# Regrouping the matmuls that multiply probabilities by V: pair by pair of keys, instead of strip by strip

## The chip, the cores and the metric

The kernel runs on one core of one Trainium2 chip. The metric is device time in microseconds (us) from one execution; a kernel's figure is the median of its runs. A profiled execution gives the trace from which all rows here are read.

## The reference, cut to what matters

One layer of a streaming encoder is computed for 512 prompt frames and for 8 sample streams of 16 frames each (640 columns together). RMSNorm and one input projection yield u, z_a, q, k, v, z_b and two gates; branch A is an S5 state-space scan with a GLU, branch B is windowed attention with 16 query heads, 2 key/value heads and head size 64; both are projected, gated, summed, projected once more and added to x. The part that the change touches is the last line of the two attentions, the product of the probabilities with the values:

```python
def _band_attention(q, k, v, rel_table, sinks):          # prompt: 8 chunks of 64 queries, 192 keys each
    ...
    p = _sink_softmax(s, sinks)
    o = jnp.einsum('bnhgqs,bnshd->bnqhgd', p.astype(vb.dtype), vb)

def _cached_attention(q, k, v, cache_k, cache_v, rel_table, sinks):   # sample: 16 queries, 128 + 16 keys
    ...
    p = _sink_softmax(s, sinks)
    o = jnp.einsum('bhgqs,bshd->bqhgd', p.astype(vv.dtype), vv)
```

## The kernel before, in words

The work of TensorE (PE) is a row of 102 weight units. A unit is a 2048 x 128 slice of a weight matrix times the 640 activation columns. For accuracy each fp32 operand is split into a high and a low part, so `k_tile` (L419 to L428) issues six matmuls of 320 columns, w_hi·hi, w_hi·lo and w_lo·hi over two halves of the columns. A unit of the input projection is 96 such matmuls (line L424). GpSimd (POOL) makes the low part of the weights, ScalarE (ACT) the high part, SyncE (SP) loads them; VectorE (DVE) takes the result out of PSUM.

Units 34 to 65 (the gates) run in a loop over 8 chunks c (L602), four units each. Between two units PE does small work of the S5 output and of the attention. Its order is written out by hand, and each engine executes its own list in order; semaphores alone tie the lists together:

- unit 1, then `y_unit` (S5 output, L575 and L576) and `scores` of the first kv head (L582);
- unit 2, then `turn` (transposes of the probabilities, L589 and L590) and `scores` of the second kv head;
- unit 3, then `weigh(4)` (L596), `turn`, and the sample scores (L621);
- unit 4, then the sample's transposes (L630, L631), `weigh(5)` (L596), and the sample's own weighting (L641).

`weigh` multiplies V by the transposed probabilities. The 192 keys of a chunk lie in two tiles: 128 keys in `Vm`/`PTm` and 64 keys in `Vt`/`PTt`; the sample has 128 keys in `Vsm`/`PTsm` and 16 in `Vst`/`PTst`. The even heads (`par` 0) go to PSUM partitions 0 to 63 and the odd heads (`par` 1) to partitions 64 to 127, so each matmul uses 64 of the 128 columns of the array; the main keys fill all 128 rows, the tail keys 64 (or 16). The matmul of the main keys opens an accumulation (`start`), that of the tail keys closes it (`stop`). These operands are plain fp32, and each such matmul shows as two LDWEIGHTS and two MATMUL records in the trace. An earlier stage uses the array in the same way: the products of u with the S5 input matrices (L556 to L562) also write 64 columns each, all with 128 rows, in the order strip 0 twice, strip 1 twice.

Only the last matmul of a group signals `pv_done`, on which the gating by `zbt` on DVE waits (`gate_o`, L1471).

After the eighth chunk PE goes on to the GLU units, whose first k-tiles wait one by one for `g_lo` (L1478), made by DVE behind the `gate_o` of `weigh(5)`.

Of the kernel before, what the change touches and what calls it, by code (L numbers as in the profile page):

```python
# [27 lines left out]
P = 128  # L28
# [52 lines left out]
def build(nc, xT, gain, wts, cst, onehot, rel_tab, sinks, sinks_s, a_re, a_im, log_dt, b_re, b_im, c_re, c_im,  # L81
# [20 lines left out]
    def at(name, off, shape, dt=F32):  # L102
        return nc.alloc_sbuf_tensor_at(name, shape, dt, offset=SBUF0 + 4 * off)
# [40 lines left out]
    Vm = at("Vm", M + 480, [P, HD])  # L144
    Vt = at("Vt", M + 544, [HD, HD])
    PTm = at("PTm", M + 608, [P, 512])
    PTt = at("PTt", M + 1120, [HD, 512])
    Qs = at("Qs", M + 1632, [HD, 16, ST])
    Ks = at("Ks", M + 1888, [HD, 2, SKEYS])
    Vsm = at("Vsm", M + 2176, [P, P])  # L150
    Vst = at("Vst", M + 2304, [ST, P])
# [27 lines left out]
    PTsm = at("PTsm", E + 2048 - 128, [P, 256])  # L179
    PTst = at("PTst", E + 2048 + 128, [ST, 256])  # L180
# [41 lines left out]
    with ctx:  # L222
# [3 lines left out]
        ps = ctx.enter_context(nc.psum_tensor("ps", [P, 8, 512], F32))  # L226
# [51 lines left out]
        def acc(p):  # L278
            return ps[:, 2 * p:2 * p + 2, 0:HALF]
# [138 lines left out]
        def _(pe):  # L418
            def k_tile(outs, p, k, k0, nk, act_tiles):  # L419
                c = (k0 + k) * P  # L420
                hi, lo = act_tiles
                for w, act in ((w_hi, hi), (w_hi, lo), (w_lo, hi)):
                    for h in range(2):
                        last = nc.tensor.matmul(outs[:, h, :], w[p][:, c:c + P],  # L424
                                                act[k][:, h * HALF:(h + 1) * HALF],
                                                start=(k == 0 and w is w_hi and act is hi),
                                                stop=(k == nk - 1 and w is w_lo))
                return last  # L428
# [9 lines left out]
            def in_unit(n, p, before=None, whole=True):  # L438
                if whole:
                    pe.wait_ge(w_split, n + 1)  # L440
                pe.wait_ge(acc_free, n - 1)
                product(acc(p), p, 0, KT, x_tiles, before).then_inc(proj_done, 1)
# [14 lines left out]
            for k in range(KT):  # L457
                for p in range(2):
# [5 lines left out]
                    last = k_tile(acc(p), p, k, 0, KT, x_tiles)  # L464
# [84 lines left out]
            for b in range(8):  # L549
# [6 lines left out]
                for j in range(4):  # L556
                    for g2 in range(2):
                        for ri in range(2):
                            col = (2 * (j % 2) + ri) * NCH
                            last = nc.tensor.matmul(ps[64 * g2:64 * g2 + 64, 4 + 2 * (b % 2) + j // 2, col:col + NCH],  # L560
                                                    Bst[b // 2 % 2][:, 4 * (b % 2) + j, ri, 64 * g2:64 * g2 + 64],
                                                    U[:, 2 * (4 * b + j) + g2, :], start=True, stop=True)  # L562
# [7 lines left out]
            def y_unit(c):  # L570
                pe.wait_ge(y_loaded, 272 * c + 272)
                pe.wait_ge(h_staged, 64 * c + 64)
                for g in range(8):
                    out = ps[:, 6 + g % 2, (g // 2) * NCH:(g // 2 + 1) * NCH]
                    nc.tensor.matmul(out, Mst[:, g, :], Ust[:, g, :], start=True, stop=False)  # L575
                    last = nc.tensor.matmul(out, Cst[:, g, :], Hst[:, g, :], start=False, stop=True)  # L576
                last.then_inc(y_done, 1)

            def scores(c, kv):
                pe.wait_ge(qk_loaded, 64 * c + 32 * kv + 32)  # L580
                for j in range(4):
                    last = nc.tensor.matmul(ps[:, 4 + j // 2, (j % 2) * BAND:(j % 2 + 1) * BAND],  # L582
                                            Qp[:, 2 * j:2 * j + 2, :].rearrange("p a q -> p (a q)"), Kb[:],
                                            start=True, stop=True)
                last.then_inc(scored, 1)

            def turn():
                for j in range(4):
                    nc.tensor.transpose(ps[:, 6, j * P:(j + 1) * P], Sb[:, j, 0:P], ident[:])  # L589
                    last = nc.tensor.transpose(ps[0:64, 7, j * P:(j + 1) * P], Sb[:, j, P:BAND], ident[:])  # L590
                last.then_inc(turned, 1)

            def weigh(bank):
                for keys, pt in ((Vm, PTm), (Vt, PTt)):
                    for par in range(2):
                        last = nc.tensor.matmul(  # L596
                            ps[64 * par:64 * par + 64, bank, 0:256].rearrange("p (j q) -> p j q", j=4), keys[:],
                            pt[:].rearrange("k (j a q) -> k j a q", j=4, a=2)[:, :, par, :],
                            start=keys is Vm, stop=keys is Vt)
                last.then_inc(pv_done, 1)  # L600

            with pe.Fori(0, 8) as c:  # L602
                n = U_G + 4 * c
                in_unit(n, 0)
                y_unit(c)
                pe.wait_ge(o_copied, 3 * c + 1)
                scores(c, 0)
                in_unit(n + 1, 1)
                pe.wait_ge(gelu_done, c + 1)
                pe.wait_ge(probs, 3 * c + 1)  # L610
                turn()
                scores(c, 1)
                in_unit(n + 2, 0)
                pe.wait_ge(pt_copied, 3 * c + 1)
                pe.wait_ge(probs, 3 * c + 2)
                pe.wait_ge(vb_loaded, 64 * c + 32)
                weigh(4)
                turn()
                pe.wait_ge(smp_loaded, 80 * c + 80)
                for kv in range(2):  # L620
                    last = nc.tensor.matmul(ps[:, 5, kv * SKEYS:(kv + 1) * SKEYS],  # L621
                                            Qs[:, 8 * kv:8 * kv + 8, :].rearrange("p a q -> p (a q)"),
                                            Ks[:, kv, :], start=True, stop=True)
                last.then_inc(scored, 1)
                in_unit(n + 3, 1)
                pe.wait_ge(pt_copied, 3 * c + 2)
                pe.wait_ge(probs, 3 * c + 3)
                smp = Sb[:].rearrange("p j s -> p (j s)")
                for kv in range(2):
                    nc.tensor.transpose(ps[:, 6, kv * P:(kv + 1) * P], smp[:, kv * SKEYS:kv * SKEYS + P], ident[:])  # L630
                    last = nc.tensor.transpose(ps[0:ST, 7, kv * P:(kv + 1) * P],  # L631
                                               smp[:, kv * SKEYS + P:(kv + 1) * SKEYS], ident[:])
                last.then_inc(turned, 1)
                pe.wait_ge(vb_loaded, 64 * c + 64)
                weigh(5)
                pe.wait_ge(o_copied, 3 * c + 2)
                pe.wait_ge(pt_copied, 3 * c + 3)
                for kv in range(2):
                    for keys, pt in ((Vsm, PTsm), (Vst, PTst)):
                        for par in range(2):  # L640
                            last = nc.tensor.matmul(  # L641
                                ps[64 * par:64 * par + 64, 4, kv * 64:kv * 64 + 64].rearrange("p (j q) -> p j q", j=4),
                                keys[:, 64 * kv:64 * kv + 64],
                                pt[:, kv * P:(kv + 1) * P].rearrange("k (j a q) -> k j a q", j=4, a=2)[:, :, par, :],
                                start=keys is Vsm, stop=keys is Vst)
                last.then_inc(pv_done, 1)

            def glu_unit(n, p, first=False):
# [1005 lines left out]
```

## Time and profile before

| | us |
|---|---|
| median of 3 runs (lowest to highest) | 1678.48 (1676.86 to 1678.74) |
| profiled execution, its own time | 1676.86 |
| span of the profiled execution | 1675.1 |
| PE busy (matmul) in that span | 1606.0 (96%) |
| PE weight loads busy | 1570.5 (94%) |
| DVE busy | 680.1 (41%) |
| ACT busy | 462.8 (28%) |
| POOL busy | 492.3 (29%) |

The profile splits the busy time by engine and cuts the span into 40 slices. PE is at nine tenths or more in nearly all of them; the thinner slices are the first two (loading and preparing) and two at 80% and 60% between 209 and 293 us (the norms of q and k). The ends of matmuls are modelled, so what a group of matmuls costs is read from the starts of what follows, not from the busy time. Three more parts of the profile are used below: the chain of waits, which follows the work that ended last back to the start; the timeline; and the waits of one engine.

### The profile page before, as it was taken

Reading aid. Unit: us, or ns where it says so; the run is one execution under the profiler, and the core shown is the slowest. Engines: PE = TensorE matmul, PEld = TensorE weight load, DVE = VectorE, ACT = ScalarE, POOL = GpSimd, SP = SyncE. Lnnn points to the kernel's source line nnn. Section 1 sums busy time; section 2 is a strip of 40 time slices with the busy share of each in tenths; the row PEclk is TensorE's granted clock in tenths of the full one; section 3 lists DMA queues with packets and bytes.
Section 4 is the critical chain, followed back from the end, with each engine's and each line's share of the span. In section 5 each row is a group of like instructions: output and inputs, shape, how many; then the busy total and the mean of one; then the engine's idle time right before and its main releaser. Section 6 shows DMA issues by size and latency. Waiting matters only on the chain.

```text
span 1675.1 us, 27579 instructions
## 1 busy us (share of the span) xinstructions
PE 1606.0 (96%) x11119; PEld 1570.5 (94%) x11119; DVE 680.1 (41%) x1039; ACT 462.8 (28%) x560; POOL 492.3 (29%) x120
## 2 busy tenths in 40 slices
PE   7899986999999899999999999999999999899999
PEld 7899975999999899999999999998999999899999
DVE  7788864761688413213132131326721111600000
ACT  7311220221111134434344343335411111311110
POOL 4322312322332232222232322322433333333331
PEclk9999987999999899999999999999999999999999
DMA  7543339233322344445445454454343333233331
GB/s 257 136 144 122 115 123 161 83 115 124 118 99 91 115 126 114 137 118 127 124 118 135 121 129 116 123 171 164 120 139 122 122 122 122 79 120 120 121 122 39
DMA packets 162256, 208.33 MB, mean 124 GB/s; under 512 B 106354, under 2 KB 123554, under 8 KB 148516
## 3 DMA queue, kind: packets, MB, share of 16 engines
q1 hardware_dynamic: 45392, 123.82, 22.7%
q10 hardware_dynamic: 116820, 83.89, 19.0%
q8 instruction: 32, 0.52, 0.1%
q14 instruction: 12, 0.10, 0.0%
HBM read 162.27 MB, written 42.77 MB: 122 GB/s over the span
## 4 chain that ended last, share of the span: by engine, by line
PE 78%; DVE 13%; issue 4%; ACTq 3%; ACT 2%; DVEq 0%; DMA 0%; SPq 0%
PE ps L424 70%; DVE rc L1136 3%; DVE pt L1136 2%; ACTq L696 2%; DVE H L1136 2%; PE ps L582 1%; PE ps L596 1%; PE ps L576 1%; PE ps L575 1%; DVE ssum L1127 1%; DVE sq L1144 1%; PE ps L446 1%; DVE sq L1136 1%; DVE g_lo L1478 1%; DVE mix_lo L1545 1%
## 5 line engine op out<-in xcount | busy, mean ns | idle before, releaser
L391 POOL TENSOR_TENSOR w_lo<-raw,w_hi 128x2048 fp32r<-128x2048 f32 (+1 forms) x111 | 490.3, 4419 | 1157.0 <-ACT w_hi L693 1157.0
L424 PE MATMUL ps<-x_hi,w_hi 128*128 128x320 f32 x2112 | 492.7, 315 | 34.8 <-DVE E L1319 17.7
L424 PE MATMUL ps<-x_lo,w_hi 128*128 128x320 f32 x2112 | 484.7, 311 | 0.0
L424 PE MATMUL ps<-x_hi,w_lo 128*128 128x320 f32 x2112 | 484.1, 311 | 0.0
L693 ACT ACTIVATE w_hi<-raw 128x2048 fp32r<-128x2048 f32 (+1 forms) x111 | 196.8, 1776 | 787.7 <-PE ps L424 573.2
L424 PEld LDWEIGHTS ps<-x_hi,w_hi 128*128 128x128 f32 x2112 | 356.3, 190 | 40.6 <-DVE E L1319 18.7
L424 PEld LDWEIGHTS ps<-x_lo,w_hi 128*128 128x128 f32 x2112 | 356.8, 190 | 0.0
L424 PEld LDWEIGHTS ps<-x_hi,w_lo 128*128 128x128 f32 x2112 | 356.2, 189 | 0.0
L1319 DVE TENSOR_TENSOR E<-ps,rinv 128x640 f32<-128x640 f32 x58 | 47.6, 824 | 343.4 <-PE ps L424 328.7
L693 ACT ACT_TABLE_LOAD x76 | 97.5, 1283 | 115.2 <-issue 89.4
L424 PE MATMUL ps<-mix_hi,w_hi 128*128 128x320 f32 x512 | 118.0, 312 | 5.5 <-DVE mix_lo L1545 5.5
L424 PE MATMUL ps<-mix_lo,w_hi 128*128 128x320 f32 x512 | 117.5, 311 | 0.0
L424 PE MATMUL ps<-mix_hi,w_lo 128*128 128x320 f32 x512 | 117.3, 311 | 0.0
L1566 DVE TENSOR_TENSOR E<-ps,E 128x640 f32<-128x640 f32 x16 | 13.2, 824 | 203.4 <-PE ps L424 203.4
L424 PEld LDWEIGHTS ps<-mix_hi,w_hi 128*128 128x128 f32 x512 | 86.1, 189 | 6.2 <-DVE mix_lo L1545 6.2
L424 PEld LDWEIGHTS ps<-mix_lo,w_hi 128*128 128x128 f32 x512 | 86.5, 189 | 0.0
L424 PEld LDWEIGHTS ps<-mix_hi,w_lo 128*128 128x128 f32 x512 | 86.4, 189 | 0.0
L693 ACT ACTIVATE E<-E 128x640 f32<-128x640 f32 x57 | 41.8, 736 | 140.5 <-DVE E L1319 110.4
L1136 DVE TENSOR_TENSOR E<-ps,E 128x640 f32<-128x640 f32 x16 | 13.2, 824 | 165.0 <-PE ps L424 165.0
L424 PE MATMUL ps<-brb_hi,w_hi 128*128 128x320 f32 x256 | 58.4, 309 | 0.0
L424 PE MATMUL ps<-bra_hi,w_hi 128*128 128x320 f32 x256 | 58.4, 309 | 0.0
L424 PE MATMUL ps<-brb_lo,w_hi 128*128 128x320 f32 x256 | 58.3, 309 | 0.0
(200 smaller groups left out, 1699.8 us busy)
## 6 DMA issues: line engine op xcount, KB each, us to landing
raw<-in_wts SPq DMA_DIRECT2D x99, 1024.0 KB, 4.8
g_scr<-E ACTq DMA_DIRECT2D x32, 320.0 KB, 2.2
E<-g_scr ACTq DMA_DIRECT2D x32, 320.0 KB, 3.1
x_raw<-in_xT SPq DMA_DIRECT2D x16, 320.0 KB, 8.1
z_scr<-E ACTq DMA_DIRECT2D x16, 320.0 KB, 2.2
E<-in_xT ACTq DMA_DIRECT2D x16, 320.0 KB, 2.9
out_yT<-E ACTq DMA_DIRECT2D x16, 320.0 KB, 2.2
c_scr<-powers ACTq DMA_DIRECT2D x16, 256.0 KB, 4.0
```

Of the source, the lines that this page charges most:

```text
L391: return nc.gpsimd.tensor_tensor(w_lo[p][:, cols], raw[p][:, cols], w_hi[p][:, cols].bitcast(F32), ALU.subtract)
L424: last = nc.tensor.matmul(outs[:, h, :], w[p][:, c:c + P], act[k][:, h * HALF:(h + 1) * HALF], start=(k == 0 and w is w_hi and act is hi), ...
L446: last = nc.tensor.matmul(ps[:, bank + h, 0:HALF], weights[:], src[:, h * HALF:(h + 1) * HALF], start=True, stop=True)
L575: nc.tensor.matmul(out, Mst[:, g, :], Ust[:, g, :], start=True, stop=False)
L576: last = nc.tensor.matmul(out, Cst[:, g, :], Hst[:, g, :], start=False, stop=True)
L582: last = nc.tensor.matmul(ps[:, 4 + j // 2, (j % 2) * BAND:(j % 2 + 1) * BAND], Qp[:, 2 * j:2 * j + 2, :].rearrange("p a q -> p (a q)"), K ...
L596: last = nc.tensor.matmul(ps[64 * par:64 * par + 64, bank, 0:256].rearrange("p (j q) -> p j q", j=4), keys[:], pt[:].rearrange("k (j a q) ...
L693: return nc.scalar.activation(out, in_, func, **kw)
L696: act.dma_start(out, src).then_inc(s, 16)
L1127: ins = v.tensor_tensor(ssum[:], ssum[:], sq[k % 2][:], ALU.add)
L1136: st.inc(v.tensor_tensor(out, a, b, op))
L1319: v.tensor_tensor(halves(Eb[p][:]), acc(p), halves(rinv[:]), ALU.mult).then_inc(acc_free, 1)
```

## The change

The same matmuls with the same operands are issued in another order. Before, both strips (`par` 0 and 1) of the main keys came first and both strips of the tail keys after; now the main and the tail matmul of one strip come one behind the other, then those of the other strip. The semaphore is still raised by the last one.

```diff
             def weigh(bank):
-                for keys, pt in ((Vm, PTm), (Vt, PTt)):
-                    for par in range(2):
-                        last = nc.tensor.matmul(
-                            ps[64 * par:64 * par + 64, bank, 0:256].rearrange("p (j q) -> p j q", j=4), keys[:],
-                            pt[:].rearrange("k (j a q) -> k j a q", j=4, a=2)[:, :, par, :],
-                            start=keys is Vm, stop=keys is Vt)
+                for par in range(2):
+                    out = ps[64 * par:64 * par + 64, bank, 0:256].rearrange("p (j q) -> p j q", j=4)
+                    nc.tensor.matmul(out, Vm[:], PTm[:].rearrange("k (j a q) -> k j a q", j=4, a=2)[:, :, par, :],
+                                     start=True, stop=False)
+                    last = nc.tensor.matmul(out, Vt[:],
+                                            PTt[:].rearrange("k (j a q) -> k j a q", j=4, a=2)[:, :, par, :],
+                                            start=False, stop=True)
                 last.then_inc(pv_done, 1)
...
                 for kv in range(2):
-                    for keys, pt in ((Vsm, PTsm), (Vst, PTst)):
-                        for par in range(2):
-                            last = nc.tensor.matmul(
-                                ps[64 * par:64 * par + 64, 4, kv * 64:kv * 64 + 64].rearrange("p (j q) -> p j q", j=4),
-                                keys[:, 64 * kv:64 * kv + 64],
-                                pt[:, kv * P:(kv + 1) * P].rearrange("k (j a q) -> k j a q", j=4, a=2)[:, :, par, :],
-                                start=keys is Vsm, stop=keys is Vst)
+                    for par in range(2):
+                        out = ps[64 * par:64 * par + 64, 4, kv * 64:kv * 64 + 64].rearrange("p (j q) -> p j q", j=4)
+                        nc.tensor.matmul(out, Vsm[:, 64 * kv:64 * kv + 64],
+                                         PTsm[:, kv * P:(kv + 1) * P].rearrange("k (j a q) -> k j a q", j=4, a=2)[:, :, par, :],
+                                         start=True, stop=False)
+                        last = nc.tensor.matmul(out, Vst[:, 64 * kv:64 * kv + 64],
+                                                PTst[:, kv * P:(kv + 1) * P].rearrange("k (j a q) -> k j a q", j=4, a=2)[:, :, par, :],
+                                                start=False, stop=True)
                 last.then_inc(pv_done, 1)
```

On PE, in the loop over the chunks, `weigh(4)` with what follows it (`Vm` and `PTm` are the main keys and their probabilities, `Vt` and `PTt` the tail), before:

```order
L596 MATMUL ps<-PTm,Vm 64x256 x2
L596 MATMUL ps<-PTt,Vt 64x256 x2
L589 MATMUL ps<-ident,Sb 128x128
L590 MATMUL ps<-ident,Sb 64x128
```

and with the change:

```order
L596 MATMUL ps<-PTm,Vm 64x256
L598 MATMUL ps<-PTt,Vt 64x256
L596 MATMUL ps<-PTm,Vm 64x256
L598 MATMUL ps<-PTt,Vt 64x256
L589 MATMUL ps<-ident,Sb 128x128
L590 MATMUL ps<-ident,Sb 64x128
```

Four matmuls stay four; main and tail keys now alternate twice where they changed over once. Nothing else moves around them.

On PE at the end of a chunk, `weigh(5)` and the sample's weighting (`Vsm`, `PTsm` main, `Vst`, `PTst` tail), before:

```order
L596 MATMUL ps<-PTm,Vm 64x256 x2
L596 MATMUL ps<-PTt,Vt 64x256 x2
L641 MATMUL ps<-PTsm,Vsm 64x64 x2
L641 MATMUL ps<-PTst,Vst 64x64 x2
L641 MATMUL ps<-PTsm,Vsm 64x64 x2
L641 MATMUL ps<-PTst,Vst 64x64 x2
```

and with the change:

```order
L596 MATMUL ps<-PTm,Vm 64x256
L598 MATMUL ps<-PTt,Vt 64x256
L596 MATMUL ps<-PTm,Vm 64x256
L598 MATMUL ps<-PTt,Vt 64x256
L642 MATMUL ps<-PTsm,Vsm 64x64
L645 MATMUL ps<-PTst,Vst 64x64
L642 MATMUL ps<-PTsm,Vsm 64x64
L645 MATMUL ps<-PTst,Vst 64x64
L642 MATMUL ps<-PTsm,Vsm 64x64
L645 MATMUL ps<-PTst,Vst 64x64
L642 MATMUL ps<-PTsm,Vsm 64x64
L645 MATMUL ps<-PTst,Vst 64x64
```

Here twelve matmuls stay twelve, and the runs of two of a kind have become runs of one.

## Rows read from the trace of the kernel before

**Rows 1.** Busy time by windows: one whole chunk, then later stretches

```profile
core 0: us, PE busy (x) PEld busy (x) DVE busy (x) ACT busy (x) POOL busy (x), PEclk, DMA share, GB/s
...
683.40:752.80 69.40, 69.34 (x490) 66.70 (x489) 18.98 (x34) 27.79 (x42) 18.51 (x5) 1.00 0.48 124
...
1150.00:1163.00 13.00, 10.10 (x68) 7.80 (x65) 12.72 (x12) 12.97 (x11) 1.91 (x1) 1.00 0.59 209
...
1438.00:1448.00 10.00, 6.47 (x42) 5.76 (x40) 9.23 (x9) 10.00 (x15) 3.73 (x1) 1.00 0.20 66
1448.00:1455.00 7.00, 5.03 (x19) 5.03 (x20) 7.00 (x9) 0.58 (x1) 1.23 (x1) 0.51 0.44 150
```

**Rows 2.** Waits of PE, 565 to 1165 us: total, times, longest

```profile
PE ps L424 <- DVE E L1319: 7.8, 1, 7.8
PE ps L424 <- DVE g_lo L1478: 2.9, 8, 0.9
```

**Rows 3.** Chain that ended last, chunk 2: start us, us, what

```profile
683.42 1.34 PE ps L582 x8
...
715.09 1.16 PE ps L596 x8
...
732.67 1.16 PE ps L596 x8
733.89 1.12 PE ps L641 x16
735.01 14.28 PE ps L424 x96
```

**Rows 4.** Timeline of PE, 715 to 717.2 us: start, length, instruction

```profile
715.02 0.65 PE L596 MATMUL ps<-PTm,Vm 128*64 128x256 f32 x4
715.60 0.65 PE L596 MATMUL ps<-PTt,Vt 64*64 64x256 f32 x4
716.18 0.33 PE L589 MATMUL ps<-ident,Sb 128*128 128x128 f32 x1
...
717.00 0.27 PE L590 MATMUL ps<-ident,Sb 128*64 128x128 f32 x1
717.21 0.76 PE L621 MATMUL ps<-Ks,Qs 64*128 64x144 f32 x4
```

**Rows 5.** Timeline of PE, only what starts or runs in 715.0 to 715.1 us

```profile
715.02 0.44 PE L596 MATMUL ps<-PTm,Vm 128*64 128x256 f32 x2
```

**Rows 6.** Chain that ended last, S5 input products of an earlier stage

```profile
376.43 2.46 PE ps L560 x64
```

**Rows 7.** Timeline of PE before the scores, 682.9 to 684.8 us

```profile
682.81 0.39 PE L575 MATMUL ps<-Ust,Mst 128*128 128x80 f32 x2
683.03 0.39 PE L576 MATMUL ps<-Hst,Cst 128*128 128x80 f32 x2
683.25 1.51 PE L582 MATMUL ps<-Kb,Qp 65*128 65x192 f32 x8
```

**Rows 8.** Timeline of DVE, 731 to 736 us

```profile
733.34 0.40 DVE L1464 COPY PTst<-ps 16x256 f32<-16x256 f32 x1
734.03 0.42 DVE L1471 TENSOR_TENSOR Ob<-ps,zbt 128x256 f32<-128x256 f32 x1 [0.29 <-PE ps L596]
```

**Rows 9.** Timeline of all engines, end of the last chunk, 1149.5 to 1152 us

```profile
1149.58 0.65 PE L596 MATMUL ps<-PTt,Vt 64*64 64x256 f32 x4
1150.16 0.34 PE L641 MATMUL ps<-PTsm,Vsm 128*64 128x64 f32 x4
1150.28 0.42 DVE L1471 TENSOR_TENSOR Ob<-ps,zbt 128x256 f32<-128x256 f32 x1 [0.43 <-PE ps L596]
1150.42 0.33 PE L641 MATMUL ps<-PTst,Vst 16*64 16x64 f32 x4
1150.62 5.40 DVE L1478 TENSOR_TENSOR g_lo<-G,g_hi 128x640 fp32r<-128x640 f32 x4
...
1150.95 0.33 PE L641 MATMUL ps<-PTst,Vst 16*64 16x64 f32 x4
```

## The prediction

> **What bounds the kernel now.** I read the busy time by windows first. A chunk of the loop takes 69.40 us, and PE is busy in 69.34 of them [rows 1]; the next engine, ACT, is at 27.8. Then the waits of PE over the whole stage, 565 to 1165 us: one of 7.8 us ahead of the first unit, and eight of 2.9 us together behind the last chunk, all on `g_lo` [rows 2]. Between them PE waits for no other engine in this list. The chain of waits says the same: in a chunk it runs from one piece of PE to the next, and the pieces that the change touches are in it with their full length, 1.16 us for each `weigh` (twice a chunk) and 1.12 us for the sample's part [rows 3]. So a microsecond added to these pieces is a microsecond added to the kernel, unless it falls on one of the few places where PE waits anyway. There are 8 chunks, so 16 `weigh` and 8 sample parts.
>
> **How these pieces spend their time.** What matters is whether two matmuls run beside each other. In the narrow view of 715.0 to 715.1 us two MATMUL records of `PTm` start in the same hundredth of a microsecond, 715.02, and both are over within 0.44 [rows 5]: these are the two strips. All four records of `PTm` are over by the start of `PTt` at 715.60, so 0.58 us holds both strips, and the pair of `PTt` takes 0.58 again (to 716.18) [rows 4]. Were the four in sequence, they would need more: eight records of the scores, which use all columns and cannot overlap, take 1.34 us, 0.168 each for 192 columns [rows 3], so 0.223 for 256 and 0.89 for four. Two of them, one strip, would need 0.45. The slot of 0.58 is then one strip's work plus about 0.1, with the other strip free.
>
> That 0.1 is the second thing to see. A switch of form leaves a gap: the last transpose (128 rows) starts at 717.00, and the sample scores (64 rows) at 717.21, where a transpose of this kind takes 0.11 [rows 4]: 0.10 is lost. Where the form in the last column of the tile stays 128*128 or 65*128, pairs of records follow at 0.22, two times 0.11, also into the scores [rows 7]. So going from 128 to 64 rows costs the same 0.10 that a `PTm` to `PTt` step has. The Trainium skill has this as a rule (TensorEngine Tiling (Array Packing), Key Properties): changing the tiling mode, not just the tile, drains the engine. By that rule `PTm` (128*64) and `PTt` (64*64) could never run beside each other, and the sum below would stand as it is; the 0.10 agrees with it.
>
> **The change, part by part.**
>
> *`weigh`, 16 times.* Before: both strips of the main keys, switch, both strips of the tail keys, two slots. Now: main 0, tail 0, main 1, tail 1. Neighbours either share the strip, so cannot run beside each other, or (tail 0 and main 1) differ in rows, 64 against 128, which means a switch. I take four slots in a row. A slot without its partner is 0.01 shorter at most, as the partner starts within 0.01: 4 × 0.575 = 2.30 for 1.16, so +1.14. Over 16: +18.2 us. The unknown is the pair tail 0 and main 1, which the trace never shows as neighbours. Bounds: they share a slot fully, three slots, +0.57; or the switch costs 0.2 where it cost 0.1, for two more of them +0.2, so +1.34. I take +1.14, as the rows with a switch all show a full stop.
>
> *The sample's part, 8 times.* Four slots now: 1150.16, 1150.42, one not listed, 1150.95, so 0.26 each [rows 9], with main and tail (128*64 and 16*64) in turn and both strips in each. Afterwards eight slots: +4 × 0.255 = +1.02. Bounds: +0.26 if neighbours of unlike strip and form overlap (eight matmuls in five slots, since each tail can then go with the next main), and +1.4 with dearer switches. In the last chunk it is hidden (below), so 7 × 1.02 = +7.1 us.
>
> *What already waited.* In the chain of an ordinary chunk the sample's first product comes 1.22 behind the start of `weigh(5)` (732.67 to 733.89 [rows 3]) and is itself counted from after its first load; in the last chunk it follows the `PTt` records at 0.58 (1149.58 to 1150.16 [rows 9]), so two slots make 1.16. Between the two lies about 0.1: in the ordinary chunk it waits for the copy of `PTst` on DVE, which ends at 733.34 + 0.40 = 733.74 [rows 8]. With `weigh(5)` 1.14 longer that copy is over before. This gives back 7 × 0.11 = 0.8 us.
>
> *The last chunk.* `weigh(5)` releases `gate_o` at 1150.28, and behind it on DVE stand the `g_lo` tiles, from 1150.62, four in 5.40 [rows 9], on which the first GLU unit waits tile by tile [rows 2]. This shift of 1.14 passes through whole; it is in the 16 above. The sample's part of this chunk runs on PE while DVE makes the tiles: PE needs 0.89 us per tile (six matmuls at 14.28 / 96 = 0.149 [rows 3]) where DVE needs 1.35, so PE, at most 0.3 late for the first tile, has caught up by the second. Cost nothing. If DVE were faster here, up to 1.0 would show.
>
> *Queues behind.* No wait is added or moved. `gate_o` comes 1.1 later, then the copies of the next transposes; what PE needs of them is due after a whole unit, 14 us later. Units keep their length, and POOL, ACT and SP are paced by units.
>
> The sum: 18.2 + 7.1 − 0.8 = +24.5 us. The profiled execution took 1676.86, span 1675.1, so it would be 1701.4. It is the lowest of the three runs shown; their median is 1678.48, 1.6 above. On the median I predict **1703 us**.
>
> **The clock.** The granted clock is 1.00 through the chunks and at 1150 to 1163, and 0.51, so practically the lower level, 1.2 GHz, for 7 us from 1448, after ten microseconds with PE busy in only 6.5 [rows 1]. All of that is 25 us later now and may catch a lowered stretch that is shorter or longer; at half speed a stretch of 7 us costs 3.4, so I allow 3 either way. The same cause may lie behind the 1.9 us between the runs before.
>
> **Rivals.**
>
> *A: unlike neighbours overlap.* Tail 0 and main 1 use different columns, so the order alone would cost one slot per `weigh`. For it: the S5 products run in just such an order, strip 0 twice, strip 1 twice, and take 2.46 us for 64 records, 0.038 each [rows 6], where full-width records of the same 80 columns take 0.11 [rows 7]; so the order of strips by itself does not stop the overlap. The Trainium skill (TensorEngine Tiling (Array Packing), Key Properties) also says that different tiles can load weights and multiply in parallel. By this reading the sum would be 16 × 0.57 + 7 × 0.26 − 0.8 = +10.1, so 1688.6. Against it: there all have 128 rows, here the rows differ, and at each change of rows the trace shows the gap. Chance 0.09.
>
> *B: the lower clock reaches into the chunks.* Half the array now idles through 4.4 us of each chunk end. If PE's clock fell once per chunk as it did at 1448, that would be 8 × 3.4 = 27 us on top: about 1730. Against: PE never stops in it, and at 1150 to 1163, busy in 10.1 of 13, the clock stayed [rows 1]. Chance 0.03.
>
> *C: not slower.* The two strips don't in truth overlap (ends of matmuls are modelled, starts may be those of the queue), or PE has slack in the chunk that the list of waits does not name; the place is `weigh`, the price nothing, and it decides as soon as four matmuls take 1.16 us in any order. Then 1678, with a gain of at most the 0.8 above. For it speaks little: 0.89 us of serial work does not fit into 0.58, and 69.34 of 69.40 us are busy. Chance 0.04.
>
> **How the numbers follow.** The forecast: 0.84, with its own range 1698 to 1708: the slots and switches within 3, the clock within 3. A 0.09, B 0.03, C 0.04. A range of 1696 to 1708 leaves out A, B, C and the edges of the first, 2 in 10. What this kernel's measurement can tell from no change is about 0.2%, 3.4 us. Slower by more: the forecast, A and B, 0.95 after rounding down for the unforeseen; within 0.2%: 0.03; faster: 0.02.
>
> **What the changed profile would show.** The chunk goes from 69.40 to about 72.7 us, PE still busy throughout. In the timeline the records of a `weigh` come as four groups of two, 0.57 apart, none starting with another in the same hundredth; the sample's part as eight groups 0.25 apart. If main 1 starts with tail 0, A is right, and a chunk is 70.8. If the records come in four groups but the chunk stays at 69.4, C. PEclk under 1.00 between 614 and 1170 is B. The last chunk's `g_lo` tiles start 1.1 later relative to its transposes. I am wrong in the sum if single-strip slots are not near 0.57 and 0.25.

## The result, and the profile after

| | before | after |
|---|---|---|
| median (lowest to highest), 4 runs each | 1678.61 (1676.86 to 1679.47) | 1705.24 (1702.49 to 1707.63) |
| span of the profiled execution | 1675.1 | 1702.3 |

The changed kernel is slower: ratio 1.0165, 95% interval 1.014 to 1.019. That is +26.6 us on the medians; 1703 was forecast, with 1696 to 1708 as the range. Over all 25 executions of the changed kernel on record the median is 1704.77; three of them lie apart, at 1714.88 to 1715.58, and what is different in them is open, as no trace of them was kept.

First the head of the page of the changed kernel, its span and busy times:

```profile
span 1702.3 us, 27579 instructions
PE 1634.4 (96%) x11119; PEld 1586.4 (93%) x11119; DVE 683.2 (40%) x1039; ACT 462.5 (27%) x560; POOL 493.2 (29%) x120
```

The instructions are the same in number. PE is busy for 28 us more and its weight loads for 16 us more. The added busy time is not added work: a record that stands alone counts in full, where two beside each other count once.

The timeline of PE in the third unit's gap of chunk 2, changed kernel (start, length, instruction, as in [rows 4]):

```profile
719.16 0.65 PE L596 MATMUL ps<-PTm,Vm 128*64 128x256 f32 x2
719.74 0.64 PE L598 MATMUL ps<-PTt,Vt 64*64 64x256 f32 x2
720.31 0.65 PE L596 MATMUL ps<-PTm,Vm 128*64 128x256 f32 x2
720.89 0.64 PE L598 MATMUL ps<-PTt,Vt 64*64 64x256 f32 x2
721.46 0.33 PE L589 MATMUL ps<-ident,Sb 128*128 128x128 f32 x1
```

Four slots of 0.575 us stand where [rows 4] has two of 0.58. In the narrow view of 719.2 to 719.3 us, which answers to [rows 5], there is now one record where there were two:

```profile
719.16 0.43 PE L596 MATMUL ps<-PTm,Vm 128*64 128x256 f32 x1
```

The sample's part at the end of the first chunk in the same way, with the first weight unit of the next chunk behind it:

```profile
666.10 0.33 PE L642 MATMUL ps<-PTsm,Vsm 128*64 128x64 f32 x2
666.36 0.32 PE L645 MATMUL ps<-PTst,Vst 16*64 16x64 f32 x2
...
667.63 0.33 PE L642 MATMUL ps<-PTsm,Vsm 128*64 128x64 f32 x2
667.89 0.32 PE L645 MATMUL ps<-PTst,Vst 16*64 16x64 f32 x2
668.15 0.56 PE L424 MATMUL ps<-x_hi,w_hi 128*128 128x320 f32 x2
...
670.07 0.73 PE L424 MATMUL ps<-x_lo,w_hi 128*128 128x320 f32 x2
670.60 0.73 PE L424 MATMUL ps<-x_hi,w_lo 128*128 128x320 f32 x2
```

Eight slots fill 666.10 to 668.15, 0.256 each, as forecast. The last two rows show what was not: the records of the unit behind it lengthen from the usual 0.46 to 0.73. The windows around this place, and around the same place one chunk later (us, busy and count of PE, PEld, DVE, ACT, POOL, then the granted clock, DMA share, GB/s):

```profile
664.00:668.20 4.20, 4.20 (x25) 2.13 (x23) 1.37 (x4) 0.87 (x1) 0.00 (x0) 1.00 0.10 23
668.20:672.10 3.90, 3.90 (x17) 3.90 (x17) 0.29 (x1) 3.06 (x3) 2.78 (x1) 0.56 0.05 11
672.10:681.00 8.90, 8.90 (x63) 8.90 (x62) 0.00 (x0) 1.28 (x1) 1.81 (x1) 1.00 0.92 225
...
742.30:746.00 3.70, 3.70 (x26) 3.70 (x27) 0.29 (x1) 3.04 (x3) 2.61 (x1) 1.00 0.04 9
```

Behind the stretch of `weigh(5)` and the sample's part the granted clock drops to its lower level, 1.2 GHz, for most of 3.9 us (the mean of the 3.9 us is 0.56); a chunk later, behind the same work, it stays at 1.00. What a drop costs is read from the chain of waits, in the first unit of each chunk and in the starts of the scores:

```profile
613.49 1.34 PE ps L582 x8
...
668.22 15.81 PE ps L424 x96
687.56 1.34 PE ps L582 x8
...
742.29 14.28 PE ps L424 x96
760.10 1.34 PE ps L582 x8
...
814.83 15.81 PE ps L424 x96
834.17 1.34 PE ps L582 x8
```

A unit with a drop takes 15.81 us instead of 14.28, 1.53 more. The chunks take 687.56 − 613.49 = 74.07 with the drop, and 760.10 − 687.56 = 72.54 without. Of the seven chunk periods three have it, in the chunks from 613, 760 and 907 us.

So the 27.2 us between the two spans are made up as follows:

| part | us | how it is read |
|---|---|---|
| ahead of the first scores | −0.5 | 613.99 to 613.49 |
| seven chunks, slots | +22.0 | 7 × (72.54 − 69.40) |
| seven chunks, clock | +4.6 | 3 × 1.53 |
| last chunk, scores to first `g_lo` | +2.3 | 50.80 to 53.06 |
| from there to the end | −1.1 | 524.5 to 523.4 |

Of the last row 0.9 lies in the last units: in the chain their stretch takes 220.69 us (from 1478.11) for 221.57 (from 1449.97), and the lowered stretch around their start is the shorter one, with a mean of 0.83 from 1476 to 1486 where [rows 1] has 0.51 over 7 us.

The last chunk, all engines, to be held against [rows 9]:

```profile
1178.51 0.33 PE L642 MATMUL ps<-PTsm,Vsm 128*64 128x64 f32 x2
1178.61 0.42 DVE L1473 TENSOR_TENSOR Ob<-ps,zbt 128x256 f32<-128x256 f32 x1 [1.55 <-PE ps L598]
...
1178.95 5.11 DVE L1480 TENSOR_TENSOR g_lo<-G,g_hi 128x640 fp32r<-128x640 f32 x4
...
1180.30 0.32 PE L645 MATMUL ps<-PTst,Vst 16*64 16x64 f32 x2
1180.55 0.87 PE L424 MATMUL ps<-g_hi,w_hi 128*128 128x320 f32 x2
```

DVE waits 1.55 for PE where it waited 0.43, and the `g_lo` tiles follow the gating as before. From the scores of this chunk to `g_lo` it is 53.06 us (1125.89 to 1178.95) for 50.80, two times 1.13. The sample's part runs beside the first tiles. PE's waits on `g_lo` have shrunk, which is the cover used up:

```profile
PE ps L424 <- DVE g_lo L1480: 1.0, 4, 0.4
```

It was eight waits with 2.9 us in [rows 2].

### The profile page after: what moved, and what is told of

Its sections match the earlier page's. It is cut to its first block, busy times and chain, and to the rows that moved or that the text cites. A ratio compares the mean times of both kernels' runs of the same rounds, so it can differ in the third digit from the quotient of the medians.

```text
span 1702.3 us, 27579 instructions
## 1 busy us (share of the span) xinstructions
PE 1634.4 (96%) x11119; PEld 1586.4 (93%) x11119; DVE 683.2 (40%) x1039; ACT 462.5 (27%) x560; POOL 493.2 (29%) x120
## 4 chain that ended last, share of the span: by engine, by line
PE 76%; DVE 14%; issue 4%; ACTq 3%; ACT 2%; DVEq 0%; DMA 0%; SPq 0%
PE ps L424 67%; DVE rc L1138 3%; DVE pt L1138 3%; ACTq L698 2%; DVE H L1138 2%; PE ps L582 1%; PE ps L596 1%; PE ps L598 1%; DVE powers L1138 1%; PE ps L576 1%; PE ps L575 1%; DVE ssum L1129 1%; DVE sq L1146 1%; PE ps L446 1%; ACTq L777 1%
## 5 line engine op out<-in xcount | busy, mean ns | idle before, releaser
L424 PE MATMUL ps<-brb_hi,w_lo 128*128 128x320 f32 x256 | 58.4, 309 | 0.0
L424 PE MATMUL ps<-bra_hi,w_lo 128*128 128x320 f32 x256 | 58.4, 309 | 0.0
```

Source lines behind the costliest of these rows:

```text
L424: last = nc.tensor.matmul(outs[:, h, :], w[p][:, c:c + P], act[k][:, h * HALF:(h + 1) * HALF], start=(k == 0 and w is w_hi and act is hi), ...
```

## The experiments

Each run is a kernel of its own, and its medians are compared with runs of the kernel before on the same chip. The chunk period is the distance between the scores (L582) of neighbouring chunks in the trace.

| run | median | before, same chip | difference | chunk period |
|---|---|---|---|---|
| weigh alone regrouped | 1693.38 | 1676.71 | +16.7 | 71.54 |
| sample's part alone regrouped | 1686.59 | 1676.71 | +9.9 | 70.39, one 71.91 |
| main 0, tail 1, tail 0, main 1 | 1683.94 | 1676.71 | +7.2 | 70.27 |
| strip 0 alone in weigh | 1676.94 | 1676.71 | +0.2 | 69.40 |
| regrouped, tails filled to 128 rows | 1672.38 | 1677.44 | −5.1 | 68.85 to 68.96 |
| order of before, tails filled | 1673.49 | 1677.44 | −4.0 | 68.89 |
| the same and two more edits | 1668.81 | 1677.44 | −8.6 | 68.15 to 68.34 |
| changed kernel again | 1703.48 | 1677.44 | +26.0 | 72.54, three 74.06 |
| end of chunk twice, both strips | 1693.69 | 1675.77 | +17.9 | 71.48 |
| end of chunk twice, strip 0 | 1693.80 | 1675.77 | +18.0 | 71.40, one 72.88 |

### One half of the change at a time

The first takes only the new `weigh`, the second only the new loop of the sample's part; the diffs are the two pieces of the change.

> Only weigh is regrouped (main, tail of strip 0, then of strip 1); the sample's part stays as before. Theory (a switch between 128 and 64 rows empties the array, and neighbours in one strip or of unlike rows never overlap): each weigh takes four slots of 0.57 us, 2.3 for 1.16, so the chunk is 69.40 + 2.28 - 0.11 = 71.6 us and the kernel +17.5 us, plus up to 1.5 us for each drop of the granted clock. Rival A (unlike strips overlap): three slots, 1.73, chunk 70.4, +8 us. Clock: the stretch of half-used array at the end of a chunk is 3.3 us here, where it is 4.3 in the changed kernel; if the length of that stretch is what makes the clock drop in every second chunk, fewer or no drops between 614 and 1160 us; if any change of the period does it, as many.

Measured: +16.7 us, ratio 1.0102 (1.0085 to 1.0119), chunk 71.54, where 71.6 was expected and 70.4 by rival A. No drop of the clock in the seven periods, one in the last chunk (from 1170.5 us). The chain of waits of this kernel in chunk 2:

```profile
735.41 0.57 PE ps L596 x2
735.98 0.57 PE ps L598 x2
736.56 0.57 PE ps L596 x2
737.13 0.57 PE ps L598 x2
737.71 1.05 PE ps L642 x16
```

The four slots stand next to a sample's part of 1.05 that now follows at once, without the waiting for `PTst`. What that gives back is read from the start of `weigh(5)` to the start of the next unit: 2.34 us in [rows 3] (732.67 to 735.01) and 3.35 here (735.41 to 738.76), so 1.01 more, where two more slots make 1.14 or 1.15. That is 0.13 given back, for the 0.11 of the sum.

> Only the sample's part is regrouped; weigh stays as before. Theory: eight slots of 0.256 us for four of 0.26, +1.0 per chunk, hidden in the last: chunk 70.4 us, kernel +7.1 us. The wait of the sample's part for the copy of PTst stays. Rival A: five slots, +0.26 per chunk, +1.8 us. The two halves together should make the 24.5 us of the sum without the clock. Clock: stretch of 3.2 us, as in the run with weigh alone.

Measured: +9.9 us, ratio 1.0069 (1.0051 to 1.0086). The chunk is 70.39, as expected, +0.99; one of seven has a drop and 71.91, and there is another in the last chunk. Slots alone make 6.9 us, for the 7.1 expected. The other 3 us are in part the clock: the span of its trace is 9.5 us longer than in the trace of the kernel before, of which 6.9 are slots and 1.5 the drop, 2.0 lie ahead of the first scores (615.99 for 613.99), which no run explains, and −0.9 behind the last chunk's. The runs of this kernel also lie far apart, 1686.05 to 1691.90. The two halves add up in the chunk: 2.14 + 0.99 = 3.13 us, 3.14 in the changed kernel. That the medians add up to the tenth as well, 16.7 + 9.9 = 26.6 us, is luck, given those 2.0 us.

### Which neighbours may overlap

```diff
-                for keys, pt in ((Vm, PTm), (Vt, PTt)):
-                    for par in range(2):
+                for k, (keys, pt, par) in enumerate(((Vm, PTm, 0), (Vt, PTt, 1), (Vt, PTt, 0), (Vm, PTm, 1))):
```

> weigh in the order main 0, tail 1, tail 0, main 1; the sample's part as before. Neighbours of unlike strip are here also of unlike rows (main 0 with tail 1, tail 0 with main 1), the two tails are of one form. Theory: tail 1 and tail 0 share a slot, each main stands alone: three slots, 1.73 us, chunk 69.40 + 1.14 - 0.11 = 70.4, kernel +8.5 us. Rival A (what counts is the strip alone): two slots, 1.16 us, chunk 69.4, no change. Rival (nothing overlaps unless the same weights are issued twice in a row): the tails would share a slot too, so this does not tell that one from the theory.

Measured: +7.2 us, ratio 1.0045 (1.0028 to 1.0062), chunk 70.27. Its timeline of PE:

```profile
714.48 0.65 PE L595 MATMUL ps<-PTm,Vm 128*64 128x256 f32 x2
715.06 0.65 PE L595 MATMUL ps<-PTt,Vt 64*64 64x256 f32 x4
715.63 0.65 PE L595 MATMUL ps<-PTm,Vm 128*64 128x256 f32 x2
```

Three slots: main 0 alone, both tails together, main 1 alone. Main 0 and tail 1 use different columns of the array and still do not overlap, and tail 0 and main 1 neither. Rival A falls with this. The chunk is 0.13 shorter than expected. In `weigh(5)` main 1 has the form of the sample's first matmul behind it, and the two overlap in part (in chunk 2 the sample's first record starts at 733.93, ahead of main 1's second record at 734.06); in `weigh(4)` the three slots are whole.

```diff
-                    for par in range(2):
+                    for par in range(1):
```

(in `weigh` alone)

> weigh leaves out the odd heads (strip 1): main 0, tail 0, two matmuls for four; everything else as before. Theory: the second strip costs nothing but its 0.006 us of start, so two slots stay two slots of 0.575: chunk 69.4, no change of the kernel (within 0.2 us). Rival C (the strips don't overlap and the records mislead): half the matmuls gone, 0.5 us per weigh less, -8 us.

Measured: +0.2 us, ratio 1.000 (0.999 to 1.0009), chunk 69.40. Two matmuls cost what four did:

```profile
783.33 0.65 PE L596 MATMUL ps<-PTm,Vm 128*64 128x256 f32 x2
783.90 0.64 PE L596 MATMUL ps<-PTt,Vt 64*64 64x256 f32 x2
784.48 0.33 PE L589 MATMUL ps<-ident,Sb 128*128 128x128 f32 x1
```

So the second strip was free before, and rival C falls.

### Taking the switch away

The tail tiles get 128 rows, those behind the keys filled with zeros once ahead of the loop, so that main and tail are both 128*64. The loads and copies still write the rows of the keys alone (these lines are left out of the diff).

```diff
-    Vt = at("Vt", M + 544, [HD, HD])
-    PTt = at("PTt", M + 1120, [HD, 512])
-    Vst = at("Vst", M + 2304, [ST, P])
-    PTst = at("PTst", E + 2048 + 128, [ST, 256])
+    Vt = at("Vt", M + 544, [P, HD])
+    PTt = at("PTt", M + 1120, [P, 512])
+    Vst = at("Vst", M + 2304, [P, P])
+    PTst = at("PTst", E + 2048 + 128, [P, 256])
...
+            for t in (Vt, PTt, Vst):
+                st.inc(v.memset(t[:], 0.0))
+            st.inc(v.memset(PTst[:], 0.0))
```

First on the changed order:

> The changed order in weigh and in the sample's part, with the tail tiles filled up with zero rows to 128, so that main and tail have one form, 128*64; the numbers computed stay the same. Theory (the switch of rows forbids the overlap, not the order of strips): no switch inside, so tail 0 runs beside main 1: weigh at most 3 slots of 0.48 and a gap, 1.55 for 2.30, and if PE takes main 1 ahead, 1.0 to 1.2. Chunk between 69.0 and 70.1 us where the changed kernel has 72.5; kernel -2 to +6 us against before. Rival (neighbours that add to the same strip in turn never overlap with the other strip, whatever their rows): four slots, only the gaps gone, weigh 1.95, sample's part 1.3 to 1.5, chunk about 71.3, kernel +14 us.

Measured: 1672.38, ratio 0.9966 (0.9954 to 0.9979), chunk 68.85 to 68.96. It is not only back at the kernel before but 5.1 us below it, outside the −2 to +6 expected, as the chunk is below the 69.0 that I had as its lower end. Seven chunks make −3.7 of it, and the spans of the two traces differ by 3.9. Its timeline of PE in chunk 2, and the narrow view of 714.2 to 714.4 us, the last row:

```profile
714.26 0.66 PE L597 MATMUL ps<-PTm,Vm 128*64 128x256 f32 x4
714.74 0.61 PE L599 MATMUL ps<-PTt,Vt 128*64 128x256 f32 x4
715.28 0.33 PE L590 MATMUL ps<-ident,Sb 128*128 128x128 f32 x1
...
714.26 0.44 PE L597 MATMUL ps<-PTm,Vm 128*64 128x256 f32 x2
```

The program has main 0, tail 0, main 1, tail 1. The trace has all four records of the mains ahead of the first record of a tail, the mains from 714.26 and the tails from 714.74: PE took main 1 ahead of tail 0. So the order of the hand-written list is not always the order on the array. The gap between them has gone as well: 0.48 to the tails, and 1.02 from the first record to the transposes, where it was 1.16. The rival of this run, that adding to one strip in turn stops the overlap, falls; it would have had four slots. With one form the order of the strips costs nothing, and with the two forms the grouped order of before has the fewest changes: the loss needs both, unlike rows and an order that alternates them.

> The order of before, tails filled up with zero rows to 128. Theory: the same two slots per weigh, without the gap of 0.1 between main and tail: weigh 1.06, sample's part without three or four gaps; chunk 69.40 - 0.1 - 0.3 to 0.4 = 68.9 to 69.0 us, kernel -3 to -4 us. weigh(5) gains nothing as the sample's part behind it waits for the copy of PTst on DVE. Rival (the gap belongs to the change of operands, not of rows): no change. Rival (128 rows for 16 cost time by themselves): slower than before.

Measured: 1673.49, ratio 0.9979 (0.9968 to 0.999), chunk 68.89, in the range expected. The two orders give the same chunk within 0.1 us, and the intervals of their ratios overlap, so the 1.1 us between their differences says nothing. All engines at the end of chunk 2:

```profile
732.41 0.65 PE L597 MATMUL ps<-PTm,Vm 128*64 128x256 f32 x4
...
732.89 0.60 PE L597 MATMUL ps<-PTt,Vt 128*64 128x256 f32 x4
733.15 0.40 DVE L1466 COPY PTst<-ps 16x256 f32<-16x256 f32 x1
...
733.70 0.34 PE L642 MATMUL ps<-PTsm,Vsm 128*64 128x64 f32 x4 [0.21 <-DVE PTst L1466]
733.83 0.32 PE L642 MATMUL ps<-PTst,Vst 128*64 128x64 f32 x4
```

The slots inside the sample's part have gone from 0.26 to 0.12 or 0.13. Half of each was the switch. And the wait for the copy of `PTst`, which before had to be worked out from the ends of records, is now named: 0.21 us.

### A version that beats both

Two more edits on the order of before with the tails filled: `Qs` and `Ks` filled to 128 rows in the same way, and the copy ahead of the last unit's evacuation on DVE.

```diff
+                copy_pt(c, 2, PTsm, PTst, ST, 256)
                 if not last:
                     g_evac(c, 3)
-                copy_pt(c, 2, PTsm, PTst, ST, 256)
```

> As the run before, and two more edits: Qs and Ks of the sample scores are filled up to 128 rows too (two switches per chunk less, -0.2 us), and DVE copies the sample's transposes before it takes the last unit out of PSUM, so that the sample's part need not wait (-0.2 us more). Chunk 68.5 us, kernel -6 to -7 us against before. If these waits and gaps were not on the path, as the run before.

Measured: 1668.81 for 1677.44, ratio 0.9949 (0.9932 to 0.9966), chunk mostly 68.15, so better than the 68.5 and the −6 to −7 us expected. Both edits came in one run, and what each is worth was not measured apart. Two rows of its chain of waits, the sample scores and the sample's part:

```profile
716.20 0.49 PE ps L622 x4
...
732.21 0.60 PE ps L642 x16
```

The sample scores took 0.68 or 0.69 with the switch to 64 rows (in the kernel before, the changed one and the two with filled tails), the sample's part 1.12 in [rows 3] and 0.69 with filled tails. It is the fastest kernel of this study, 8.6 us under the one before.

### The clock

> The changed kernel unchanged, once more. If the drops of the granted clock behind the half-used stretch are its own, they come again: some of the chunks at 74.1 us and the others at 72.5, with a drop of 3.4 us right behind the sample's part in each long one, though not in the same chunks. If they were an accident of that one run, all chunks at 72.5.

Measured: +26.0 us, ratio 1.0159 (1.0142 to 1.0176). Chunk periods 74.06, 72.56, 74.07, 72.54, 72.54, 74.04, 72.56: three drops again, not in the same chunks, and again one in the last chunk. They belong to the changed kernel. Some executions seem to lose more than these two traces show, whose mean granted clock is 0.983: of the four runs behind the median two had 0.983 and 0.984 and took 1702.49 and 1703.80 us, and two had 0.980 and took 1707.63 and 1706.69. Where in the kernel those lose it was not traced.

The next two give the stretch at the end of a chunk the same length with both strips in use, and with one. `weigh` has two more arguments for it, how often its loop over main and tail keys runs and how many strips it does; the second kernel has 1 for the last 2 here, and one strip in the sample's part, so it leaves out half of the work of this stretch:

```diff
-                weigh(5)
+                weigh(5, 2, 2)
...
-                for kv in range(2):
+                for kv in (0, 1, 0, 1):
```

> The order of before, but weigh(5) and the sample's part are each done twice at the end of a chunk (the second time opens its accumulation anew, so the same is computed): a stretch as long as in the changed kernel, 2 x 1.16 + 2 x 1.05 = 4.4 us, with as many switches, but both strips of the array in use. Chunk 69.40 + 1.16 - 0.11 + 1.05 = 71.5 us. If the clock fell in the changed kernel because half of the array idled, no drop behind the stretch here, all chunks at 71.5; if the length of the stretch with its gaps is what counts, drops in some of the seven chunks, those 1.5 us longer.

Measured: +17.9 us, ratio 1.0107, all seven periods 71.48 to 71.50. No drop.

> The same doubled stretch with strip 0 only (the odd heads are left out in weigh(5) and in the sample's part; weigh(4) is whole): the same length, 4.4 us, the same switches, half of the array idle, as in the changed kernel. Both theories expect drops of the granted clock in some chunks here; the pair of runs differs in the second strip alone. If neither of the two shows drops, the cause is in something else of the changed kernel, and stays open.

Measured: +18.0 us, ratio 1.0105, six periods of 71.40 and one of 72.88. The windows around that one, and behind the stretch of the same chunk of the kernel with both strips below it:

```profile
879.60:883.20 3.60, 3.60 (x21) 1.89 (x20) 1.06 (x3) 0.58 (x1) 0.00 (x0) 0.98 0.03 8
883.20:886.60 3.40, 3.40 (x14) 3.25 (x14) 0.29 (x1) 3.35 (x3) 2.00 (x1) 0.52 0.13 30
```

```profile
881.50:885.00 3.50, 3.50 (x30) 3.36 (x29) 0.29 (x1) 3.47 (x3) 1.90 (x1) 1.00 0.16 37
```

The second strip alone differs between the two, and there is one drop against none. That is one event, from one trace of each, and the medians of the two are equal, so a cause is not shown: neither that it is the idle strip nor that it is the length of the stretch. What is seen over all profiles: in the periods of the chunks six drops in two profiles of the changed kernel, one with the sample's part alone regrouped, one with strip 0 twice, and none in the other eight profiles, the kernel before among them. Behind the `weigh(5)` of the last chunk, where DVE paces PE, the two profiles of the changed kernel, both halves and the order main 0, tail 1, tail 0, main 1 have one drop more, and the other seven none.

## Why the prediction was right, and where it was not

**What bounds the kernel: right.** The chunk grew by what was added to PE, 3.14 us for 3.19 (2.28 + 1.02 − 0.11), and no other engine's wait took any of it. The 72.7 us that the prediction named for the chunk is 0.1 above its own terms (69.40 + 3.19 = 72.6); measured are 72.54 without a drop.

**Four slots per `weigh`: right in size.** 0.575 each in the trace after; by `weigh` alone 2.14 a chunk, for 2.28 − 0.11 = 2.17. Of a slot the prediction took 0.45 for the work of a strip and about 0.1 for the switch; without the switch it is 0.48.

**Eight slots in the sample's part: right.** +0.99 a chunk for +1.02.

**The wait for `PTst`: right.** It was used up in the run with `weigh` alone (0.13 given back for 0.11), and came back under its name when `weigh(5)` became shorter.

**The last chunk: right.** +2.26 to `g_lo` for 2.28, and the sample's part hidden: PE's waits on `g_lo` fell from 2.9 to 1.0 us instead. The clock also dropped there, from 1180.6 us, and PE had caught up with DVE all the same by 1186.

**The clock: wrong.** The step that failed is "the granted clock is 1.00 through the chunks", for which the sum allowed nothing and rival B had a chance of 0.03. In the trace after it falls in three of seven periods and costs 3 × 1.53 = 4.6 us. I had priced a drop at 3.4 us and taken it for all chunks or for none; it cost 1.5 us each time and came in some chunks only. By the sign that I had set for it, a granted clock under 1.00 between 614 and 1170 us, rival B came about. The argument from 1150 to 1163 us, that the clock stays while PE idles for 3 of 13 us, did not carry over. The 4.6 us are more than the whole difference between the 24.5 us summed and the 27.2 between the spans. The other parts took 1.9 back: −0.5 ahead of the first scores and −1.1 behind the last chunk, neither of them in the sum, and −0.3 in slots. The forecast of 1703 missed the median by 2.2 us, within its range. That the range held is in part luck: its 3 us for the clock were meant for the stretches after the chunks.

**The reason given for the four slots: right in the end, too narrow in its wording.** I wrote that neighbours of one strip cannot overlap and those of unlike rows mean a switch. Both hold for neighbours on the array, but the program's order is not the order on the array: with one form throughout PE took main 1 ahead of tail 0. What separates the mains in the changed kernel is the tail's 64 rows between them. The S5 products of [rows 6], which spoke for rival A, fit this: they too have one form throughout. The rule cited from the Trainium skill (TensorEngine Tiling (Array Packing), Key Properties), that changing the mode drains the engine, agrees with `weigh` and the sample's part in each run: with tail and main alternating, 0.10 us per change and no overlap across one; with the change gone, neither. The form that a record prints is not always the mode, though: the transposes of L589 and L590 in [rows 4] print `128*128` and `128*64` in turn and follow at 0.11 us without a gap (starts at 716.35, 716.46 and 716.57, among those left out there).

**Rivals.** A fell with the order main 0, tail 1, tail 0, main 1. C fell with the single strip. B came true beside the forecast, in three chunks of seven and at a small part of its price.

## What to carry to other kernels

In all of these runs small matmuls that use half of the columns ran beside each other only while the form of the tile (rows and columns) stayed the same, so keep those of one form together, or give them one form: zero rows in a tail tile cost PE nothing here and took away each switch. In a list that PE works off without waits, look at the starts of the records and not at their lengths, and count how many stand at the same hundredth.

## What the runs showed that I had not expected

- PE can take a matmul ahead of one issued earlier in the other strip. Here it did so where all were of one form (main 1 at 714.26 us, tail 0, issued before it, at 714.74).
- A tail of 16 rows costs more than the same tail with 112 rows of zeros: slots of 0.26 against 0.12 us, as the switches go.
- The granted clock can fall without a gap in PE's records (though their ends are modelled, and the 0.10 us of each switch lies in the stretch unseen): behind a stretch of 4.3 us with 4.20 of 4.20 us busy from 664.00 to 668.20, its mean was 0.56 over the next 3.9 us, in some chunks and not in others. What decides in which is open.
